# Differential heads of an attention kernel: four row groups and key halves of 384, with copies of keys and queries

## The chip, the cores and the metric

One core of one Trainium2 chip runs the whole program. The metric is the device time of one execution in microseconds (us); a run's time is the median of several executions, and a page or trace of the profile shows one execution of its own.

## The reference

Two layers of a hybrid transformer block over 512 latent and 256 context tokens of width 1024, all float32. In each layer one input projection feeds four groups of attention heads, one output projection follows, and then a mixture of experts (16 experts, two per token, and a shared one). In the second layer context tokens only serve as keys. The change touches the third group, the differential heads: four heads, each with two maps of 32 query and key channels, one value of 64, and a softmax for each map.

```
def diff_mixer(q, k, v, qc, kc, vc, ..., lam_init, ang, want_ctx):
    scale = DIFF_QK_DIM ** -0.5                  # DIFF_QK_DIM = 32
    ...
    o1 = blocked_attend(ql[:, :, :, 0:1], ((kl[:, :, :, 0], vl), (kcx[:, :, :, 0], vcx)), scale)
    o2 = blocked_attend(ql[:, :, :, 1:2], ((kl[:, :, :, 1], vl), (kcx[:, :, :, 1], vcx)), scale)
    out_lat = combine(o1, o2)                    # rms_norm(o1 - lam * o2, subln) * (1 - lam_init)
```

A latent query sees 768 keys (512 latent and 256 context), a context query the 256 context keys. The other groups are grouped-query heads with rotary positions, neighbourhood heads, and latent-compressed heads ("m").

## The kernel before, in words

All engines run programs written out by hand, and semaphores order them. A layer goes through the input projection (`unit`, `nb_unit`), attention, the output projection and the experts.

**Attention** handles one tile of 128 queries after the other: four latent tiles and, in layer 0 alone, two context tiles. A tile has ten steps, in the order of `STEPS` (line 114): d0, g0, d1, n0, d2, m0, d3, n1, g1, m1. Each step scores two softmax rows per query, m = 0 and 1: the two maps of one differential head, or two heads of another group. Their scores go to the PSUM tiles S0 and S1 (two banks of 512 columns each), one for each m.

The loop at line 1496 puts PE's work of step n in this order: `score` of the step (line 1361); units of the neighbourhood projection that are left over (`nb_unit`, first tile only); the value products `values` (line 1440) of an earlier head, by the table `JOBS`; `product` of the step before (line 1415), which transposes its probabilities into the PSUM tile PT, for most heads map 0 here and map 1 at the end of the step; pieces of the output projection of the tile before (`out_piece`); in the first tile, at the steps of `FAR_STEPS`, a product of the modulation weights (`mod_product`, line 1207).

The other engines take their part in the same order of steps. DVE takes the row maxima (`maxima`, line 2192), copies PT of map 0 (`out_product`, line 2251), multiplies outputs, combines the two maps of a differential head (line 2265), and from the third tile of a layer on also does the residual and the second norm of an earlier tile (`x1_sum`, `h2_scale` at line 2292, `h2_shift`). ACT takes the exponentials with their sums (`exps`, line 1086) and copies PT of map 1 (`out_product`, line 1106). `score` waits until both exponentials of the step before are done (`exp_done`); `values` wait for the copies of PT that they multiply (`pt_v`, `pt_s`); a new transpose into PT waits for the copies of the old one.

**Row groups.** Queries and keys of the differential heads lie in `qk`, transposed, 32 channels to a map. Head i has its two maps in rows 64(i mod 2) to 64(i mod 2) + 63 of slots `SL_DQ + i // 2` and `SL_DK + i // 2`, so a matmul of one map works on one group of 32 rows. Before the change:

- d1 and d3 (and d0 and d2 in a layer's first tile) multiply 512 and then 256 keys on the two groups of their rows (line 1407).
- d0 and d2 in later latent tiles multiply the 512 latent keys on groups 0 and 1 (line 1395), and the 256 context keys of both maps on group 3 (line 1398), where rows 96 to 127 of the m heads' slots hold copies. SP makes them with eight DMAs (lines 755 to 759) behind `wait_all_rounds`, and PE waits for them at the second tile (`copies_in`, line 1380).

Every float32 matmul leaves two records of its form in the trace, and two of the weight load; a transpose leaves one.

**SP** issues most DMAs from one queue. Around the change: bias and shifted values, the copies, then the modulation weights 8 to 11 (`mod_load`, line 640) and the output weights (lines 771 to 775). Weight 10 of layer 0 is loaded once the last projection unit is done. In the expert part of layer 0, SP loads the small vectors of layer 1 (`gain_load`, line 678), then the weights of the third expert block (`w_load`, line 857), and on in a loop.

## Time and profile before

| | us |
|---|---|
| median of 3 runs | 1539.6 |
| lowest and highest run | 1537.49, 1541.4 |
| span of the profiled execution | 1533.9 |
| PE busy | 1481.4 (97%) |
| DVE busy | 797.5 (52%) |
| ACT busy | 395.8 (26%) |
| 16 DMA engines, mean rate | 183 GB/s |

The profiled execution's own time is not listed beside its span. The span goes from the first to the last instruction. Engines: PE is TensorE's matrix multiplication, PEld its weight load, DVE VectorE, ACT ScalarE, POOL GpSimd, SP the engine that issues DMAs. A row of the timeline gives a start, a length and, in brackets, the idle time of the engine before it and what ended that. Matmuls are pipelined and their ends are modelled, so lengths overlap; the time that a piece of work takes on PE is read from its start to the start of the next. Attention lies at about 236 to 555 us (layer 0) and 1033 to 1290 us (layer 1).

### The profile page before, as it was taken

The page shows a single profiled execution, that of the slowest core. Times are in us where ns is not written, and L with a number is a line of the kernel's source. Part 1 is how long each engine was busy: PE and PEld are TensorE (multiplying, and loading weights), DVE is VectorE, ACT ScalarE, POOL GpSimd, SP SyncE. Part 2 cuts the span into 40 slices and gives each one's busy share as a digit, 9 for nine tenths or more (in the row PEclk, how much of TensorE's full clock was granted, in tenths as well). Part 3 has the DMA queues.
Part 4 walks back from the last instruction along what each step waited for, and adds up shares of the span by engine and source line. Part 5 has one row for each costly group of instructions (what it writes and reads, how often), then busy time and mean ns, then how long its engine had stood idle before and what let it go on. Part 6 is the DMA issues. An engine that isn't in the chain of part 4 may idle for free.

```text
span 1533.9 us, 24920 instructions
## 1 busy us (share of the span) xinstructions
PE 1481.4 (97%) x9358; PEld 988.3 (64%) x9358; DVE 797.5 (52%) x1758; ACT 395.8 (26%) x895; POOL 305.8 (20%) x457
## 2 busy tenths in 40 slices
PE   5999999999999999999999999999999999999995
PEld 4655445766665568688888554556666666788883
DVE  2323433466676646665554754524667764753335
ACT  1322113355555420000000412113455541000001
POOL 0111101000000000365552111210000000254532
PEclk9999999999999999999999999999999999999998
DMA  9642112640011187699998843113811026589994
GB/s 358 209 160 110 56 44 74 214 158 15 28 43 42 42 293 259 252 329 356 363 360 321 288 176 136 59 56 119 278 38 42 15 81 224 196 311 334 336 364 171
DMA packets 104041, 280.36 MB, mean 183 GB/s; under 512 B 20020, under 2 KB 33884, under 8 KB 94440
## 3 DMA queue, kind: packets, MB, share of 16 engines
q1 hardware_dynamic: 91168, 257.88, 46.9%
q0 software_dynamic: 12192, 21.02, 3.6%
q8 instruction: 63, 1.03, 0.3%
q14 instruction: 34, 0.28, 0.1%
q10 hardware_dynamic: 584, 0.14, 0.0%
HBM read 258.85 MB, written 38.01 MB: 194 GB/s over the span
## 4 chain that ended last, share of the span: by engine, by line
PE 91%; DMA 2%; DVE 2%; issue 2%; ACT 1%; POOL 0%; SPq 0%; DVEq 0%; POOLq 0%; ACTq 0%
PE S L1318 18%; PE S L1704 16%; PE B L1487 9%; PE S L1407 8%; PE S L1715 8%; PE PT L1428 6%; PE B L1464 6%; PE B L1342 3%; PE B L1214 2%; DMA arena<-in_w_mod 2%; PE S L1342 2%; PE S L1571 1%; PE S L1578 1%; PE S L1598 1%; PE PT L1598 1%
## 5 line engine op out<-in xcount | busy, mean ns | idle before, releaser
L1318 PE MATMUL S<-arena 128*128 128x512 f32 (+3 forms) x768 | 296.0, 535 | 2.8 <-ACT arena L979 2.8
L1704 PEld LDWEIGHTS S<-arena 128*128 128x128 f32 x2240 | 257.3, 193 | 19.4 <-issue 19.4
L1704 PE MATMUL S<-arena 128*128 128x128 f32 x2240 | 258.0, 276 | 2.6 <-issue 2.6
L1318 PEld LDWEIGHTS S<-arena 128*128 128x128 f32 x768 | 139.8, 190 | 123.2 <-issue 102.1
L1086 ACT ACTIVATE arena<-S,nmax 128x768 f32<-128x768 f32 (+1 forms) x200 | 154.8, 777 | 145.3 <-DVE nmax L2222 120.8
L1882 POOL DMA_INDIRECT arena<-h,arena x140 | 149.2, 1066 | 161.2 <-DVEq L2518 102.0
L2222 DVE TENSOR_REDUCE nmax<-S 128x1 f32<-128x768 f32 (+1 forms) x168 | 133.2, 826 | 70.4 <-PE S L1407 60.6
L1487 PE MATMUL B<-arena 128*128 128x512 f32 x320 | 153.7, 602 | 0.6 <-DVE arena L2280 0.5
L1407 PE MATMUL S<-arena 64*128 64x256 f32 (+5 forms) x624 | 135.2, 473 | 2.2 <-ACT arena L1086 2.2
L1428 PEld LDWEIGHTS PT<-cst,arena 128*128 128x128 f32 x768 | 87.1, 141 | 65.4 <-issue 51.9
L1715 PE MATMUL S<-arena 128*128 128x512 f32 x280 | 126.0, 592 | 0.0
L1428 PE MATMUL PT<-cst,arena 128*128 128x128 f32 x768 | 114.5, 278 | 5.2 <-issue 4.0
L1106 ACT ACTIVATE arena<-PT 128x768 f32<-128x768 f32 (+3 forms) x100 | 77.6, 776 | 116.7 <-PE PT L1431 63.8
L1139 ACT ACTIVATE arena<-S 128x256 f32<-128x256 f32 x35 | 13.4, 384 | 354.8 <-PE S L1704 322.7
L1464 PE MATMUL B<-arena 128*64 128x128 f32 x1536 | 101.5, 277 | 1.0 <-issue 0.9
L1464 PEld LDWEIGHTS B<-arena 128*64 128x64 f32 x1536 | 83.0, 136 | 29.2 <-issue 25.9
L1850 POOL TENSOR_TENSOR drs<-dvar,halfs 128x2 f32<-128x2 f32 x20 | 14.0, 699 | 427.7 <-DVE dvar L2209 427.7
L1407 PEld LDWEIGHTS S<-arena 64*128 64x128 f32 (+2 forms) x624 | 66.3, 186 | 49.6 <-issue 42.1
L1715 PEld LDWEIGHTS S<-arena 128*128 128x128 f32 x280 | 50.6, 190 | 51.3 <-issue 51.3
L1487 PEld LDWEIGHTS B<-arena 128*128 128x128 f32 x320 | 54.3, 190 | 42.8 <-issue 41.3
L2379 DVE STREAM_TRANSPOSE arena<-arena 128x1024 f32<-128x1024 f32 x34 | 69.3, 2038 | 20.2 <-DMA arena<-h,arena 20.0
L2634 DVE SCALAR_TENSOR_TENSOR arena<-S,arena 128x1024 f32<-128x1024 f32 x33 | 42.4, 1284 | 63.0 <-PE S L1715 55.1
(325 smaller groups left out, 1617.0 us busy)
## 6 DMA issues: line engine op xcount, KB each, us to landing
arena<-in_w_mod SPq DMA_DIRECT2D x24, 2048.0 KB, 10.5
arena<-in_moe_w_gate SPq DMA_DIRECT2D x35, 1024.0 KB
arena<-in_moe_w_up SPq DMA_DIRECT2D x35, 1024.0 KB
arena<-in_moe_w_down SPq DMA_DIRECT2D x35, 1024.0 KB
arena<-in_w_in SPq DMA_DIRECT2D x6, 2048.0 KB, 11.4
arena<-y SPq DMA_DIRECT2D x20, 512.0 KB, 6.7
arena<-mod SPq DMA_DIRECT2D x16, 512.0 KB, 6.8
arena<-in_tokens SPq DMA_DIRECT2D x12, 512.0 KB, 9.4
```

The costliest lines, as they stand in the source:

```text
L1086: act.activation(p_buffer(k, m)[:, 0:nk], (S0, S1)[m][:, c0:c0 + nk], ACT.Exp, bias=nmax[:, 2 * k + m:2 * k + m + 1], accum_out=rsum[:, 2 ...
L1106: act.activation(t_buffer(k, 1)[:, 0:width], PT[:, 0:width], ACT.Copy).then_inc(s["pt_s"], 1)
L1318: mm = pe.matmul(ubank[u % 4][:, c0:PANEL_W[p]], hT[:, k, t * P:(t + 1) * P], panel[p][:, k, c0:], start=k == 0, stop=k == KT - 1)
L1342: mm = pe.matmul(nb_bank(n)[:, 0:c1 - c0], panel[4][:, k, w0:w0 + P], hT[:, k, c0:c1], start=k == 0, stop=k == KT - 1)
L1407: mm = pe.matmul((S0, S1)[m][:, to + c0:to + c1], qk[rows, qs, cols], qk[rows, ks, key0:key0 + c1 - c0], start=True, stop=True)
L1428: tr = pe.transpose(PT[:, c0:c0 + P], p_buffer(k, m)[:, c0:c0 + P], ident)
L1464: mm = pe.matmul(B6[64 * m:64 * m + 64, 0:P], rows[:, 64 * m:64 * m + 64], bufs[m][:, j * P:j * P + P], start=j == 0, stop=j == nk // P - 1)
L1487: mm = pe.matmul(out_bank(l, t, c), OT[t % 2][:, j, :], wout[:, j, c * 512:(c + 1) * 512], start=at_ == 0, stop=at_ == KT - 1)
L1704: mm = pe.matmul(to, wgu[b][:, w, k * DE + h * P:k * DE + (h + 1) * P], XT[b][:, k, :], start=k == 0, stop=k == KT - 1)
L1715: mm = pe.matmul((S0, S1)[b][:, c * 512:(c + 1) * 512], hid[b][:, k * P:(k + 1) * P], wdn[b][:, k, c * 512:(c + 1) * 512], start=k == 0, s ...
L1882: pool.indirect_dma_start(out=xg[b][:, a * D // 4:(a + 1) * D // 4], out_offset=None, in_=h2_d[l].rearrange("t (f c) -> (t f) c", f=4), bo ...
L2222: dve.tensor_reduce(nmax[:, 2 * k + m:2 * k + m + 1], Sm[:, 0:nk], AX.X, ALU.max, negate=True).then_inc(s["neg_max"], 1)
```

## The change

For differential heads of latent tiles, from step d2 of a layer's first tile on (`on_four`), the 768 keys are cut into halves of 384. The first half is multiplied where it was, on the two row groups of the head. The second half is multiplied on the other two groups, which hold copies of the keys' second half and of the queries.

The places of the copies: queries of both slots over the rope tables (`cst`, from "cos64" on, 1024 of 1152 columns); keys of slot 0 over `gains` (384 columns); keys of slot 1 over 256 free columns (`split_keys`) and 128 more behind the attention buffers (`split_keys_end`). So d2 and d3 multiply their second half in 256 and 128 columns, d0 and d1 in one piece. SP makes the copies with ten DMAs instead of eight, 64 rows each. The tables are loaded again for layer 1 in the expert part of layer 0. The wait for copies moves from the second tile to step d2 of the first.

The second half's scores go to columns 512 to 895 of S0 and S1, that is, to their second banks; `halves_of` reads the two runs of 384 for the maximum and the exponential. Both maps signal DVE with one increment of 2.

The diff, cut to its core:

```
+HALF = NTOK // 2
+FOUR_FROM = 4
...
-        take(P * 2)
+        split_keys = take(P * 2)
...
+        split_keys_end = take(P)
+        d_queries = [cst[:, at["cos64"][0] + SEQ * p:at["cos64"][0] + SEQ * (p + 1)] for p in range(2)]
+        gains_flat = gains.rearrange("p h c -> p (h c)")
+        d_keys = [[(0, HALF, gains_flat)], [(0, 2 * P, split_keys), (2 * P, HALF, split_keys_end)]]
+        D_COPIES = 2 * 2 + 2 * sum(len(parts) for parts in d_keys)
...
+        def on_four(t, k):
+            return STEPS[k][0] == "d" and t < TL and (t > 0 or k >= FOUR_FROM)
+
+        def halves_of(a):
+            return a.rearrange("p (a c) -> p a c", a=2)[:, :, 0:HALF]
...
-                for i in (0, 2):
-                    for m in range(2):
-                        rows, to = slice(32 * m, 32 * m + 32), SL_MK + i + m
-                        sp.dma_start(qk[96:P, to, 0:SEQ], qk[rows, SL_DQ + i // 2, 0:SEQ]).then_inc(copies_in, 16)
-                        sp.dma_start(qk[96:P, to, SEQ:NTOK], qk[rows, SL_DK + i // 2, SEQ:NTOK]).then_inc(copies_in, 16)
+                for p in range(2):
+                    for r in range(2):
+                        rows, to = slice(64 * r, 64 * r + 64), slice(64 - 64 * r, P - 64 * r)
+                        sp.dma_start(d_queries[p][to], qk[rows, SL_DQ + p, 0:SEQ]).then_inc(copies_in, 16)
+                        for c0, c1, keys in d_keys[p]:
+                            sp.dma_start(keys[to, 0:c1 - c0], qk[rows, SL_DK + p, HALF + c0:HALF + c1]).then_inc(copies_in, 16)
...
                 if l == 0:
                     gain_load(1)
+                    sp.dma_start(cst[:, at["cos64"][0]:at["sin32"][1]], cst_d[:, at["cos64"][0]:at["sin32"][1]]).then_inc(tables_in, 16)
                     w_load(2, 1)
...
-                        act.activation(p_buffer(k, m)[:, 0:nk], (S0, S1)[m][:, c0:c0 + nk], ACT.Exp, bias=nmax[:, 2 * k + m:2 * k + m + 1],
+                        to, src = p_buffer(k, m)[:, 0:nk], (S0, S1)[m][:, c0:c0 + nk]
+                        if on_four(t, k):
+                            to, src = to.rearrange("p (a c) -> p a c", a=2), halves_of((S0, S1)[m])
+                        act.activation(to, src, ACT.Exp, bias=nmax[:, 2 * k + m:2 * k + m + 1],
...
-                    if n == NS * (g(0) + 1):
-                        pe.wait_ge(copies_in, 16 * 10 * (l + 1))
+                    if n == NS * g(0) + FOUR_FROM:
+                        pe.wait_ge(copies_in, 16 * (2 + D_COPIES) * (l + 1))
...
-                    if kind == "d" and i % 2 == 0 and 1 <= t < TL:
+                    if on_four(t, k):
                         for m in range(2):
                             rows, ks, qs = maps[m]
-                            pe.matmul((S0, S1)[m][:, 0:SEQ], qk[rows, qs, cols], qk[rows, ks, 0:SEQ], start=True, stop=True)
-                        for m in range(2):
-                            copy = qk[96:P, SL_MK + i + m, :]
-                            mm = pe.matmul((S0, S1)[m][:, SEQ:NTOK], copy[:, cols], copy[:, SEQ:NTOK], start=True, stop=True)
+                            pe.matmul((S0, S1)[m][:, 0:HALF], qk[rows, qs, cols], qk[rows, ks, 0:HALF], start=True, stop=True)
+                        for c0, c1, keys in d_keys[i // 2]:
+                            for m in range(2):
+                                rows = slice(64 - r0 + 32 * m, 96 - r0 + 32 * m)
+                                mm = pe.matmul((S0, S1)[m][:, SEQ + c0:SEQ + c1], d_queries[i // 2][rows, cols], keys[rows, 0:c1 - c0], start=True, stop=True)
                         mm.then_inc(s["scored"], 2)
                         return
...
-                    if l == 0 and u == 5:
-                        dve.wait_ge(tables_in, 16)
+                    if u == 5:
+                        dve.wait_ge(tables_in, 16 * (l + 1))
...
+                        elif on_four(t, k):
+                            dve.tensor_reduce(nmax[:, 2 * k + m:2 * k + m + 1], halves_of(Sm), AX.XY, ALU.max, negate=True).then_inc(s["neg_max"], 1)
```

The order of PE's instructions at steps d1 and d2 of a latent tile behind the first, before (S is S0 and S1, PT the transposes, B the values and output pieces):

```order
L1407 MATMUL S<-arena 128x512 x2
L1407 MATMUL S<-arena 128x256 x2
L1428 MATMUL PT<-cst,arena 128x128 x6
L1487 MATMUL B<-arena 128x512 x2
L1428 MATMUL PT<-cst,arena 128x128 x6
...
L1428 MATMUL PT<-cst,arena 128x128 x6
L1395 MATMUL S<-arena 128x512 x2
L1398 MATMUL S<-arena 128x256 x2
L1464 MATMUL B<-arena 64x128 x12
```

and the same place in the changed kernel:

```order
L1420 MATMUL S<-arena 128x384 x2
L1424 MATMUL S<-gains,cst 128x384 x2
L1454 MATMUL PT<-cst,arena 128x128 x6
L1513 MATMUL B<-arena 128x512 x2
L1454 MATMUL PT<-cst,arena 128x128 x6
...
L1454 MATMUL PT<-cst,arena 128x128 x6
L1420 MATMUL S<-arena 128x384 x2
L1424 MATMUL S<-arena,cst 128x256 x2
L1424 MATMUL S<-arena,cst 128x128 x2
L1490 MATMUL B<-arena 64x128 x12
```

Only the score matmuls differ; what stands before and behind them keeps its place. On SP, between the shifted values and the modulation weights, there stood before

```order
L753 DMA arena<-arena 64x3x256
L758 DMA arena<-arena 32x512 [waits round_v,round_s]
L759 DMA arena<-arena 32x256
L758 DMA arena<-arena 32x512
L759 DMA arena<-arena 32x256
L758 DMA arena<-arena 32x512
L759 DMA arena<-arena 32x256
L758 DMA arena<-arena 32x512
L759 DMA arena<-arena 32x256
L645 DMA arena<-in_w_mod 128x8x512 [waits mod_mm] x2
```

and there stand now

```order
L773 DMA arena<-arena 64x3x256
L778 DMA cst<-arena 64x512 [waits round_v,round_s]
L780 DMA gains<-arena 64x384
L778 DMA cst<-arena 64x512
L780 DMA gains<-arena 64x384
L778 DMA cst<-arena 64x512
L780 DMA arena<-arena 64x256
L780 DMA arena<-arena 64x128
L778 DMA cst<-arena 64x512
L780 DMA arena<-arena 64x256
L780 DMA arena<-arena 64x128
L665 DMA arena<-in_w_mod 128x8x512 [waits mod_mm] x2
```

so the modulation weights stand two DMAs further back in the queue.

## Rows read from the trace of the kernel before

**Rows 1.** The page: the span, the chain by engine, one group of weight loads (busy, mean ns).

```profile
span 1533.9 us, 24920 instructions
...
PE 91%; DMA 2%; DVE 2%; issue 2%; ACT 1%; POOL 0%; SPq 0%; DVEq 0%; POOLq 0%; ACTq 0%
...
L1407 PEld LDWEIGHTS S<-arena 64*128 64x128 f32 (+2 forms) x624 | 66.3, 186 | 49.6 <-issue 42.1
```

**Rows 2.** PE's timeline, second and third tile of layer 0 (start us, length us, records).

```profile
324.90 1.56 PE L1407 MATMUL S<-arena 32*128 32x512 f32 x8
326.39 0.88 PE L1428 MATMUL PT<-cst,arena 128*128 128x128 f32 x6
...
329.27 0.85 PE L1428 MATMUL PT<-cst,arena 128*128 128x128 f32 x6 [0.29 <-issue]
...
334.46 0.70 PE L1395 MATMUL S<-arena 32*128 32x512 f32 x2
...
335.53 1.53 PE L1464 MATMUL B<-arena 128*64 128x128 f32 x24
...
344.79 1.56 PE L1407 MATMUL S<-arena 32*128 32x512 f32 x8 [0.24 <-ACT arena L1086]
...
349.57 0.82 PE L1428 MATMUL PT<-cst,arena 128*128 128x128 f32 x6
...
367.75 0.70 PE L1395 MATMUL S<-arena 32*128 32x512 f32 x2
```

**Rows 3.** PE's timeline, a score of 256 keys in a context tile.

```profile
485.02 0.70 PE L1407 MATMUL S<-arena 32*128 32x256 f32 x4
485.66 0.44 PE L1428 MATMUL PT<-cst,arena 128*128 128x128 f32 x2
```

**Rows 4.** The timeline of ACT and weight loads: copies of PT and what follows them.

```profile
269.53 0.81 ACT L1106 ACTIVATE arena<-PT 128x768 f32<-128x768 f32 x1 [1.88 <-PE PT L1428]
...
334.56 0.81 ACT L1106 ACTIVATE arena<-PT 128x768 f32<-128x768 f32 x1 [0.47 <-PE PT L1428]
...
367.86 0.92 ACT L1106 ACTIVATE arena<-PT 128x896 f32<-128x896 f32 x1 [2.33 <-PE PT L1431]
...
368.84 0.45 PEld L1464 LDWEIGHTS B<-arena 128*64 128x64 f32 x8 [0.36 <-issue]
```

**Rows 5.** DVE's timeline behind d1, second and third tile of layer 0.

```profile
326.49 1.82 DVE L2222 TENSOR_REDUCE nmax<-S 128x1 f32<-128x768 f32 x2 [1.33 <-PE S L1407]
328.23 0.95 DVE L2251 COPY arena<-PT 128x768 f32<-128x768 f32 x1
...
378.67 1.28 DVE L2292 SCALAR_TENSOR_TENSOR arena<-arena,h2s 128x1024 f32<-128x1024 f32 x1
380.09 1.82 DVE L2222 TENSOR_REDUCE nmax<-S 128x1 f32<-128x768 f32 x2
```

**Rows 6.** PE's timeline, first tile of layer 0.

```profile
269.43 1.56 PE L1407 MATMUL S<-arena 32*128 32x512 f32 x8
...
272.96 1.95 PE L1214 MATMUL B<-arena,cs 128*32 128x128 f32 x64
...
297.33 3.53 PE L1214 MATMUL B<-arena,cs 128*32 128x128 f32 x64 [2.32 <-DMA arena<-in_w_mod]
```

**Rows 7.** Groups by line and form: maxima over 256 (busy us, mean ns).

```profile
L2222 DVE TENSOR_REDUCE nmax<-S 128x1 f32<-128x256 f32 x40 | 15.2, 419 | 6.4 <-PE S L1407 6.3
```

**Rows 8.** Stretches: PE, PEld, DVE, ACT, POOL busy (x), granted clock, DMA share, GB/s.

```profile
297.40:301.00 3.60, 3.60 (x66) 3.22 (x67) 0.10 (x1) 0.00 (x0) 0.00 (x0) 0.53 1.01 234
641.00:649.00 8.00, 8.00 (x52) 6.09 (x51) 6.32 (x5) 0.38 (x1) 3.23 (x5) 1.00 0.25 65
```

**Rows 9.** The timeline of SP's DMA issues, layer 0.

```profile
235.79 0.59 SPq L758 DMA_DIRECT2D arena<-arena  x1
...
285.36 0.54 SPq L645 DMA_DIRECT2D arena<-in_w_mod  x1
```

**Rows 10.** DMA issues by name: count, size, median us to landing.

```profile
arena<-arena SPq DMA_DIRECT2D x4, 192.0 KB, 3.6
```

More of the change, by code:

```diff
@@ L364, in program @@
         h2b = xa
+        split_keys_end = take(P)
+        d_queries = [cst[:, at["cos64"][0] + SEQ * p:at["cos64"][0] + SEQ * (p + 1)] for p in range(2)]
+        assert at["cos64"][0] + 2 * SEQ <= at["sin32"][1]
+        gains_flat = gains.rearrange("p h c -> p (h c)")
+        d_keys = [[(0, HALF, gains_flat)], [(0, 2 * P, split_keys), (2 * P, HALF, split_keys_end)]]
+        D_COPIES = 2 * 2 + 2 * sum(len(parts) for parts in d_keys)
         take = region(WIN_END)
```

## Prediction

> **What bounds the kernel now.** I read the page first: TensorE (PE) carries 91% of the chain that ended last [rows 1], so a microsecond taken out of PE's order is worth a microsecond wherever nothing else ends last at that place. The span is 1533.9 us; the profiled execution's own time is not listed, and the median of the runs shown, 1539.6 us, stands 5.7 us above the span. I take the sum off the median. About 0.3% (4.6 us) is what a measurement of this kernel can tell from no change.
>
> Then PE's timeline of one tile, where I read a score of the differential ("d") heads from its own start to the start of what follows it on PE. In d1 two pairs of matmuls run on two row groups, 512 and then 256 columns each: 324.90 to 326.39, 1.49 us; d3 (344.79) is the same [rows 2]. In d2 two matmuls of 512 columns run on two groups and two of 256 one after the other on a third: 334.46 to 335.53, 1.07 us [rows 2]. In the context tile a group takes 256 columns: 485.02 to 485.66, 0.64 us [rows 3]. These lie on one line, 0.21 us + 1.66 ns x the most columns that any group takes (256: 0.64, 512: 1.06, 768: 1.49). So row groups do run beside each other, and a third one cost nothing.
>
> **What the change takes out, gross.** With 384 columns in each of four groups the line gives 0.21 + 0.64 = 0.85 us. Then d1 and d3 lose 0.64 us each, d0 and d2 0.22 us. Six latent tiles (three in each layer) give 6 x 1.72 = 10.3 us, and d2 and d3 of the two first tiles, 768 columns before, 4 x 0.64 = 2.6 us: 12.9 us in all. But a score frees PE only if what follows it is ready. So I look, step by step, at what is late next.
>
> - **d0 (six times): nothing.** After it come the value products of the last grouped head, which need the ACT copy (L1106) of the transposes just before the score. That copy runs from 367.86 for 0.92 us, to 368.78; PE goes on at 368.84, 0.06 us after the copy ends and 1.09 us after the score's start at 367.75 [rows 2, 4]. So the copy ends last already. The bounds are 0 and 0.22; I take 0, by that row.
> - **d2 in the six tiles: 0.09 us each.** The values behind it need the ACT copy from 334.56 to 335.37 [rows 4]; with the same 0.06 us more, PE can start at 335.43 to 335.44 instead of 335.53. Together 0.5 us.
> - **d1 in the tile behind a first tile (two times): 0.64 us.** PE stands 0.29 us before the transposes at 329.27 [rows 2]; it waits for the DVE copy from 328.23 to 329.18, which is queued behind both maxima (326.49, 1.82 us) [rows 5]. This chain starts with the end of the score, and DVE idled 1.33 us before it, so all of it moves by 0.64. Together 1.3 us.
> - **d1 in the two tiles after that (four times): 0.2 us.** There DVE is still in the h2 scaling (L2292, 378.67 + 1.28 = 379.95) when the shorter score would end at 379.35; the maxima, at 380.09 before [rows 5], can start only 0.14 to 0.23 us earlier, and the copy behind them, which PE waits for, likewise. Together 0.8 us.
> - **d3 in the six tiles: 0.64 us.** PE starts it late, by an ACT wait of 0.24 us, so the copies before it have had more time than elsewhere; behind it PE has 3.3 us of transposes and output pieces (344.79 + 1.49 = 346.28 to 349.57) [rows 2] against 1.82 us of maxima, 0.95 us of copy [rows 5] and the 0.1 us from a score's end to the first maximum. Together 3.8 us.
> - **First tiles.** d2 begins at 269.43, and the ACT copy that its successor needs ends at 269.53 + 0.81 = 270.34 [rows 4, 6]; 270.41 instead of 269.43 + 1.49 = 270.92 is 0.5 us, in both layers 1.0. d3 gives 0.64 in layer 1. In layer 0 it gives nothing: PE waits 2.32 us at 297.33 for modulation weights whose load starts at 285.36, ahead of d3 [rows 6, 9], so PE only waits longer.
>
> The sum is 0.5 + 1.3 + 0.8 + 3.8 + 1.0 + 0.6 = 8.0 us.
>
> **What it adds.** d2 and d3 split their second half into 256 and 128 columns on one group. The 512 + 256 of d1 lies on the line, which makes the split free; the other bound is a weight load of 0.186 us [rows 1] behind one pass of 128 columns, by the line 128 x 1.66 / 2 = 0.106 us, so 0.08 not hidden. d2 has the ACT copy over it; d3 pays 0 to 0.08 seven times; I take 0.2 us in all. The maxima and exponentials read two runs of 384: the runs of 768 before also cross two PSUM banks, so I take 0. The upper end treats them as two instructions: 256 elements take 0.42 us [rows 7] and 768 some 0.95 [rows 5], so two of 384 would take 1.1, 0.15 us more a map; on the path of d1 that is 0.3 us, six times 1.8 us. Below nothing is excluded, since the elements stay the same. SP issues ten copies instead of eight, at some 0.6 us each from 235.79 [rows 9]: the last starts near 241.5 and, even with the 3.6 us that copies of 192 KB take to land [rows 10], is in by 246, over 23 us before the new wait at 269.43. Queued behind it on SP is a load of modulation weights, 1.3 us later, whose products stand at 272.96 [rows 6]; even by the 12.0 us from the issue at 285.36 to the product that waited for it [rows 6, 9] it is in by 255. The reload of the rope tables (0.59 MB) goes into a stretch in which the DMA engines were busy 0.25 of the time [rows 8]: 0, at most the 0.6 us of one more issue on SP [rows 9]. The wait on DVE in layer 1 finds it landed long before.
>
> So 8.0 - 0.2 = 7.8 us, and 1539.6 - 7.8 = **1531.8 us**.
>
> **Rivals.**
> 1. *The fourth group overlaps only in part.* The trace has three groups of 32 rows at work and never four. If the fourth cost a third of the way from 0.85 to 1.49, a score would take 1.06 us: d1 gives 0.43 (twice) and 0.2 (four times), d3 0.43 seven times, d2 0.43 in each first tile: 0.9 + 0.8 + 3.0 + 0.9 = 5.6 us, 1534.0. Against it: the third group was free. The Trainium skill, TensorE: Matmul & The Clock Gate, Part 3 (the measured speedups), has four row tiles of K = 32 and N = 512 at 3.07 times the rate of one, not four times. By that rule the estimate for the 0.64 us of streaming is 0.64 x 4 / 3.07 = 0.83, a score 1.04, and the time about that of this rival; no run here shows four tiles yet, and on three the trace does not show such a loss.
> 2. *The fourth group waits for another* (for a read of the new places or a write to the fourth bank). Then two pairs follow each other, 768 columns, 1.49 us: d1 and d3 give nothing, d0 and d2 go from 1.09 and 1.07 to 1.49, 0.41 us twelve times, so **+4.9 us, 1544.5, slower**. It decides from the point at which four groups take more than about 1.3 us. For it speaks only that the trace lacks the case.
> 3. *The softmax takes it back.* If two runs cost what two instructions do, 1.8 us go on the path of d1: 6.0 us gain, 1533.6.
> 4. *All covers are thinner than I read them*: 12.9 us gross less 0.64 (the layer 0 wait) is 12.3, 1527.3. Against it stand the copies of [rows 4].
> That the change does not do what it says is out: in the order of the built program all 28 steps have the four groups.
>
> **Numbers.** Forecast 68%; rival 1 12%, rival 2 6%, rival 3 10%, rival 4 4%. Over all lies a spread of the runs of about 2 us (1537.5 to 1541.4). One more unknown: the product after the 2.32 us wait ran 3.53 us with the granted clock at 0.53 [rows 6, 8], the 1.2 GHz level for nearly all of it; a wait that is 0.64 longer may move or lengthen that stretch, 1.6 us either way. The range, 1528.0 to 1536.0, takes in rivals 1 and 3 and leaves out 2 and most of 4. Faster by over 0.3% (below 1535.0): nearly all of the forecast and of 4, two thirds of 1 and 3, 0.81. Within 0.3%: 0.13. Slower: rival 2, 0.06.
>
> **What would show it.** In the changed profile: a d1 or d3 score followed after 0.85 us (d1: 0.99, held by the ACT copy) and d0 still near 1.09; a PE wait before the later transposes of d1 grown from 0.29 to some 0.6 us in the third and fourth tile; the wait near 297 grown to about 3 us; no PE wait at the new semaphore. Scores of over 1.0 us after which nothing was late would make rival 1 right, 1.49 rival 2, maxima of over 1.0 us rival 3; an unchanged end of attention against its start, or a new DMA wait, would make the whole reading wrong.

## The result and the profile after

| kernel | median, us | lowest and highest | ratio to before, 95% interval |
|---|---|---|---|
| before (4 runs) | 1538.79 | 1537.49, 1541.4 | |
| changed (4 runs) | 1528.01 | 1525.45, 1529.22 | 0.9929 (0.9914 to 0.9944) |

The change made the kernel faster by 10.8 us, 0.7%; the forecast was 7.8 us (1531.8, as a ratio 0.9949), and the median stands on the lower edge of its range. The page after, its first rows and the chain:

```profile
span 1523.6 us, 25055 instructions
...
PE 1467.4 (96%) x9422; PEld 982.4 (64%) x9422; DVE 796.1 (52%) x1758; ACT 396.3 (26%) x895; POOL 307.3 (20%) x457
...
PE 90%; DMA 3%; DVE 3%; issue 2%; ACT 1%; POOL 1%; SPq 0%; DVEq 0%; POOLq 0%; ACTq 0%
```

The span is 10.3 us shorter than before [rows 1], so these two executions show nearly all of the difference of the medians. DVE has all its work left (797.5 before); PE still sets the end. PE's timeline in the second and third tile of layer 0, which answers to [rows 2] (start, length, records; a four-group score has its first halves on L1420, its second on L1424):

```profile
323.19 0.59 PE L1420 MATMUL S<-arena 32*128 32x384 f32 x2
323.20 0.59 PE L1424 MATMUL S<-gains,cst 32*128 32x384 f32 x2
...
324.25 0.85 PE L1454 MATMUL PT<-cst,arena 128*128 128x128 f32 x6
...
326.97 0.85 PE L1454 MATMUL PT<-cst,arena 128*128 128x128 f32 x6 [0.15 <-issue]
...
342.39 0.59 PE L1420 MATMUL S<-arena 32*128 32x384 f32 x2 [0.24 <-ACT arena L1111]
...
343.26 0.88 PE L1454 MATMUL PT<-cst,arena 128*128 128x128 f32 x6
...
364.73 0.59 PE L1420 MATMUL S<-arena 32*128 32x384 f32 x2
...
365.85 1.53 PE L1490 MATMUL B<-arena 128*64 128x128 f32 x24 [0.20 <-issue]
...
379.63 0.85 PE L1454 MATMUL PT<-cst,arena 128*128 128x128 f32 x6 [0.52 <-issue]
```

The reader is to see: the first pair on two groups (323.19) and the second on the other two (323.20) start together; d3 (342.39) is followed after 343.26 - 342.39 = 0.87 us instead of 1.49, d1 (323.19) after 1.06; d0 (364.73) only after 1.12, as long as before, with 0.20 us of idle time ahead of the values; and the wait behind d1 is 0.15 us in the second tile and 0.52 in the third. The maxima, by line and form (busy, mean ns), cost the same for two runs of 384 (L2248) as for one of 768 (L2250):

```profile
L2250 DVE TENSOR_REDUCE nmax<-S 128x1 f32<-128x768 f32 x72 | 67.0, 954 | 38.3 <-PE S L1433 38.3
L2248 DVE TENSOR_REDUCE nmax<-S 128x1 f32<-128x768 f32 x56 | 51.0, 952 | 16.5 <-PE S L1424 16.5
```

Now the first tiles. Of the changed kernel: the modulation products 10 and 11 of layer 0 and 10 of layer 1, what follows the last of them on PE (1080.92), the small 128x2 products ahead of m0 and m1 in layer 1 (L1416), and the granted clock of the stretch around the first product 10 (the figure behind the busy times of the five engines). A product of the modulation weights is counted by the weight that it multiplies, so product 10 waits for the load of weight 10:

```profile
295.72 1.96 PE L1239 MATMUL B<-arena,cs 128*32 128x128 f32 x64 [1.54 <-DMA arena<-in_w_mod]
...
309.64 1.95 PE L1239 MATMUL B<-arena,cs 128*32 128x128 f32 x64 [1.44 <-DMA arena<-in_w_mod]
...
1066.70 0.28 PE L1416 MATMUL S<-cst,arena 128*128 128x2 f32 x2
...
1079.03 1.96 PE L1239 MATMUL B<-arena,cs 128*32 128x128 f32 x64
1080.92 0.87 PE L1454 MATMUL PT<-cst,arena 128*128 128x128 f32 x6
...
1086.79 0.35 PE L1416 MATMUL S<-cst,arena 128*128 128x2 f32 x2
```
```profile
294.00:300.00 6.00, 4.46 (x83) 3.15 (x79) 1.64 (x8) 2.40 (x5) 0.00 (x0) 1.00 1.02 228
```

And the kernel before in layer 1, where the same product is cut in two by a stall, with the DMA queues in 1084 to 1087.5 us:

```profile
1072.44 0.28 PE L1391 MATMUL S<-cst,arena 128*128 128x2 f32 x2
...
1085.33 1.29 PE L1214 MATMUL B<-arena,cs 128*32 128x128 f32 x38
1087.30 1.06 PE L1214 MATMUL B<-arena,cs 128*32 128x128 f32 x26 [0.67 <-issue]
1088.29 0.87 PE L1428 MATMUL PT<-cst,arena 128*128 128x128 f32 x6
...
1094.16 0.35 PE L1391 MATMUL S<-cst,arena 128*128 128x2 f32 x2
```
```profile
q1 hardware_dynamic: 231, 0.88, 98.5%
q8 instruction: 1, 0.02, 2.5%
```

In layer 0 the wait of 2.32 us and the half-clock stretch behind it [rows 6, 8] became a wait of 1.54 and full clock (1.00); a new wait of 1.44 us stands at product 11. In layer 1 a stall of 0.67 us inside product 10 is gone; with it, the product had kept PE from 1085.33 to 1088.29, 2.96 us, and the unbroken one keeps it 1.89. The queue's row says what came ahead of that stall: one block of instructions, 16 KB, was fetched in that window (1084.56 to 1085.98 in the trace; PE stood still from 1086.63 to 1087.30).

**A ledger.** PE makes the 128x2 product twice in a tile, ahead of m0 and of m1 (the "k5" and "k9" anchors of the expectations), and nothing in it was changed; the distance between two of them measures what lies between. From m0 to m1 in layer 1's first tile it is 1094.16 - 1072.44 = 21.72 us by these rows before and 20.09 after. Four sections (the table takes the start of the first of the two records):

- **A**: m0 of the first tile to m0 of the second, layer 0 (d3 of the first tile, products 10 and 11; d0, d1, d2 of the second).
- **B**: on to m1 of the fourth tile, layer 0.
- **C**: m0 to m1 of the first tile, layer 1 (d3, product 10).
- **D**: on to m1 of the fourth tile, layer 1.

The forecast's terms for them: A 0.73 (d1 0.64, d2 0.09), B 3 x 0.64 + 2 x 0.29 = 2.50, C 0.64, D 2.50 + 0.73 = 3.23. Change against the first trace of before, us:

| kernel | A | B | C | D | ratio, 95% interval |
|---|---|---|---|---|---|
| changed, first trace | -2.13 | -2.53 | -1.63 | -3.26 | 0.9929 (0.9914 to 0.9944) |
| before, again | -0.35 | +0.01 | +0.17 | +0.01 | 0.9997 (0.9989 to 1.0006) |
| changed, again | -2.42 | -2.54 | -1.63 | -3.25 | 0.9941 (0.9924 to 0.9957) |
| four groups behind the first tiles only | -1.04 | -2.52 | +0.92 | -3.25 | 0.9956 (0.9942 to 0.9971) |
| the same, first tiles in six matmuls | -2.49 | -2.52 | -1.06 | -3.24 | 0.9942 (0.9928 to 0.9955) |
| before, d2 and d3 in six matmuls | -1.74 | +0.06 | -1.07 | +0.08 | 0.9991 (0.9981 to 1.0001) |
| before, 16 instructions at the start | -0.75 | 0.00 | +0.66 | +0.01 | 0.9997 (0.9985 to 1.0010) |
| changed, 240 instructions at the start | -2.31 | -2.53 | -1.63 | -3.26 | 0.9934 (0.9918 to 0.9950) |
| before, tiny products at d2 and d3 | -1.73 | +1.21 | -0.82 | +1.47 | 1.0010 (0.9999 to 1.0020) |
| changed, h2 scaling behind d1 | -2.63 | -2.50 | -1.63 | -3.22 | 0.9929 (0.9915 to 0.9944) |
| changed, ACT copy split | -2.79 | -3.27 | -1.62 | -4.32 | 0.9920 (0.9906 to 0.9935) |
| the same, h2 scaling behind n0 | -2.62 | -3.83 | -1.63 | -4.89 | 0.9912 (0.9897 to 0.9927) |
| the same, in latent tiles alone | -3.06 | -3.83 | -1.63 | -4.88 | 0.9917 (0.9903 to 0.9931) |

B and D come out as forecast to 0.03 us. A and C hold 1.4 and 1.0 us more: that is nearly the whole difference to the forecast, and the question of the first experiments. A is also the section that varies most from trace to trace: with the forecast's terms taken off, the four kernels without added matmuls in the first tiles (before, before again, four groups behind the first tiles only, before with 16 instructions) stand at 0 to -0.75, the ten others at -1.4 or below, so its 1.4 us are a rough figure.

### The profile page after: what moved, and what is told of

Read it like the earlier page. It is cut to its first block, busy times and chain, and to the rows that moved or that the text cites. A ratio compares the mean times of both kernels' runs of the same rounds, so it can differ in the third digit from the quotient of the medians.

```text
span 1523.6 us, 25055 instructions
## 1 busy us (share of the span) xinstructions
PE 1467.4 (96%) x9422; PEld 982.4 (64%) x9422; DVE 796.1 (52%) x1758; ACT 396.3 (26%) x895; POOL 307.3 (20%) x457
## 4 chain that ended last, share of the span: by engine, by line
PE 90%; DMA 3%; DVE 3%; issue 2%; ACT 1%; POOL 1%; SPq 0%; DVEq 0%; POOLq 0%; ACTq 0%
PE S L1343 19%; PE S L1730 17%; PE B L1513 9%; PE S L1741 8%; PE S L1433 6%; PE PT L1454 6%; PE B L1490 6%; PE B L1367 3%; DMA arena<-in_w_mod 2%; PE B L1239 2%; PE S L1367 2%; PE S L1597 1%; PE S L1420 1%; PE S L1604 1%; PE PT L1624 1%
## 5 line engine op out<-in xcount | busy, mean ns | idle before, releaser
L1433 PE MATMUL S<-arena 64*128 64x256 f32 (+4 forms) x496 | 110.2, 464 | 0.5 <-ACT arena L1111 0.5
L2250 DVE TENSOR_REDUCE nmax<-S 128x1 f32<-128x768 f32 (+1 forms) x112 | 82.2, 763 | 44.7 <-PE S L1433 44.6
L1433 PEld LDWEIGHTS S<-arena 64*128 64x128 f32 (+2 forms) x496 | 55.4, 187 | 37.1 <-issue 34.0
```

The costliest lines, as they stand in the source:

```text
L1433: mm = pe.matmul((S0, S1)[m][:, to + c0:to + c1], qk[rows, qs, cols], qk[rows, ks, key0:key0 + c1 - c0], start=True, stop=True)
L2250: dve.tensor_reduce(nmax[:, 2 * k + m:2 * k + m + 1], Sm[:, 0:nk], AX.X, ALU.max, negate=True).then_inc(s["neg_max"], 1)
```

## Experiments

### Both kernels once more

Before, unchanged: 

> The kernel before, unchanged, executed and traced once more. Theory A (the forecast's own steps are right; about 2.4 us of the gain that the traces show beyond them are waits outside the d scores, which land differently in every execution): the d scores, the value products and transposes repeat to 0.05 us each, but the waits outside them do not: the 3.41 us at half clock behind the product near 297 us, the 0.67 us stall inside the product near 1087 us, the 0.75 us wait on VectorE at 859.93 us or the wait-free read of h near 565 us differ in at least one place, by 0.5 us or more. Theory B (those 2.4 us belong to the change): all four places are as in the first trace to 0.1 us. Time within 0.15% of the kernel before under both.

Changed, unchanged: 

> The changed kernel once more. Theory A: ratio to before 0.993 to 0.995 (the forecast's 8.0 us is 0.9948); six tiles gain 6.5 us in the trace again (1.3 in the tile behind a first tile, 0.95 in each of the next two), the first tiles' scores 1.5 us again, and the rest of the difference of the spans comes out other than 2.4 us by at least 0.5. Theory B: ratio 0.993 and the rest of the difference again 2.4 us, with the wait at the product near 296 us at 1.5 us and no half clock behind it. Theory C (d0 and d2 give more than 0 and 0.09): a step from the d0 score to the next product under 1.0 us.

B and D repeat to 0.02 us. The second trace of before shows the half clock at product 10 and the stall again (rows of PE's timeline below); the changed kernel again shows neither, with C again -1.63. By the letter of the expectations theory A came out in part: in the second trace of before the wait on VectorE at 859.93 us is missing, and the product at half clock ran 2.70 us instead of 3.53, so the waits outside the scores do land differently, and theory B's 0.1 us was too narrow. But these differences come to 0.35 us in A and 0.17 in C, and both traces of the changed kernel lie 1.6 us or more off both traces of before, in A and in C, where the forecast has 0.73 and 0.64: so the extra belongs to the change. Theory C fell (the d0 step is 1.12 us again). Before again:

```profile
298.67 2.70 PE L1214 MATMUL B<-arena,cs 128*32 128x128 f32 x64 [2.01 <-DMA arena<-in_w_mod]
...
1087.92 1.06 PE L1214 MATMUL B<-arena,cs 128*32 128x128 f32 x26 [0.83 <-issue]
```

Time alone could not have told: this second ratio of the changed kernel, 0.9941, holds the forecast's 0.9949 in its interval, the first does not.

### Four groups only behind the first tiles

```diff
-FOUR_FROM = 4
+FOUR_FROM = NS
```

> Four groups only in the six tiles behind the first ones; d2 and d3 of the two first tiles stay on two groups as before. Theory A: the six tiles give 6.5 us (6 x 0.09 for d2, 2 x 0.6 and 4 x 0.23 for d1, 6 x 0.62 for d3), so the ratio to before is 0.9958 give or take 0.001 for the waits that land differently; slower than the changed kernel by the first tiles' 1.5 us. Theory B (the first tiles' earlier scores also remove the half-clock stretch and the stall, 2.4 us): slower than the changed kernel by about 3.5 us, and the half-clock stretch near 297 us and the stall near 1087 us are back.

B and D stay, and A and C lose their extra: half clock and a stall, of 1.59 us, are back. These are theory B's signs; the ratio, 0.9956, lies where A and B both allow it. PE's timeline of this run, products 10 of both layers:

```profile
297.69 2.96 PE L1239 MATMUL B<-arena,cs 128*32 128x128 f32 x64 [1.98 <-DMA arena<-in_w_mod]
...
1086.22 1.72 PE L1239 MATMUL B<-arena,cs 128*32 128x128 f32 x50 [1.59 <-issue]
```

### Six matmuls, without and with four groups

What of the first tile's change does it? The page shows a side of the change that the forecast left out: PE has 9422 matmul and as many weight-load instructions instead of 9358, because a d2 or d3 score is six matmuls instead of four. So d2 and d3 got six matmuls on their two (or three) groups, with no four-group score in the first kernel, and none in the first tiles of the second (there with `t == 0` in the first line, on top of the run before):

```diff
+                    if k in (4, 6) and t < TL:
+                        chunks = [(c0, c0 + 256) for c0 in range(0, nk, 256)]
...
-                            pe.matmul((S0, S1)[m][:, 0:SEQ], qk[rows, qs, cols], qk[rows, ks, 0:SEQ], start=True, stop=True)
+                            for c0, c1 in chunks[:-1] if k == 4 else [(0, SEQ)]:
+                                pe.matmul((S0, S1)[m][:, c0:c1], qk[rows, qs, cols], qk[rows, ks, c0:c1], start=True, stop=True)
```

> The kernel before, no score on four groups; only its d2 and d3 scores in latent tiles are written as six matmuls instead of four (chunks of 256 columns), so that TensorE has as many instructions, in the same places, as in the changed kernel. Theory D (the gain beyond the forecast's steps comes from where the 16 KB blocks of TensorE's instructions are fetched, which the added matmuls move): the block fetched at 293.6 us in the kernel before, beside the tail of the modulation load, is fetched near 286 us as in the changed kernel; the load is in 8.2 us after its first packet instead of 9.2; the wait at the product near 297 us is 1.2 to 1.5 us instead of 2.0 to 2.3, with no half clock behind it; and the stall of 0.7 to 0.8 us inside the product near 1087 us is gone. That is 1.4 + 0.8 = 2.2 us less outside the d scores, and ratio 0.9985 to before if the smaller chunks cost nothing. Theory E (the earlier end of the first tile's shorter scores does it): nothing of this, half clock and stall as before, ratio 1.000.

> Four groups in the six tiles behind the first ones, as in the earlier run, and the first tiles' d2 and d3 on two groups but in six matmuls of 256 columns, so that the instructions stand where they do in the changed kernel. Theory D: the half clock near 297 us and the stall near 1087 us (1.59 us in the earlier run of this form) are gone; the six tiles give 6.5 us, the moved fetches 2.2 to 2.4, together 8.8 us: ratio 0.9943. Theory E: half clock and stall as in the earlier run, ratio 0.9956.

Products 10 in PE's timeline of before in six matmuls:

```profile
298.42 1.96 PE L1214 MATMUL B<-arena,cs 128*32 128x128 f32 x64 [1.36 <-DMA arena<-in_w_mod]
...
1085.41 1.95 PE L1214 MATMUL B<-arena,cs 128*32 128x128 f32 x64
```

No half clock, no stall: A -1.74 and C -1.07 without one score on four groups, and -2.49 (that is -1.8 beside the 0.7 of d1 and d2) and -1.06 in the other. The chunks cost nothing (B +0.06). The blocks moved as expected: the one fetched at 293.63 us before is fetched at 288.55 (286.50 on the clock of the first trace, since all stands 2.05 us later here). But the load of product 10 took 8.9 us from its first to its last packet, not the 8.2 named (9.3 before), so the fetch beside the load's tail is at most part of why it lands sooner. The ratios are 0.9991 and 0.9942 where 0.9985 and 0.9943 were expected; the first interval holds 1, so it is the sections that show the effect here, not the time.

### Where the instructions must stand

Is it their number, counted from the program's start? 16 instructions in the kernel before (four more idle products near 20 us), 240 in the changed one (60 tiny products ahead of the first load):

```diff
-                            idle_products(6)
+                            idle_products(6 + 4 * (n == 2))
```
```diff
+                    for _ in range(60):
+                        pe.matmul(S1[0:32, 0:32], cs[:, 0, :], cs[:, 0, :], start=True, stop=True)
```

> The kernel before with all its scores as they were; TensorE alone has four more idle products near 20 us, where it waits for weights anyway. These are 16 instructions, as many as the six-matmul form added up to the product near 297 us. Theory D (the place of the instructions, not the scores, decides): the block that was fetched at 293.6 us is fetched near 286 to 288 us, the product near 297 us waits 1.0 to 1.5 us instead of 2.0 to 2.3 and runs at full clock (1.96 us), and the time is 1 to 2 us below the kernel before: ratio 0.999. Theory F (shorter chunks of 256 or the score's form do it): wait, half clock and stall as in the kernel before, ratio 1.000.

> The changed kernel with 60 tiny products more on TensorE at the very start, while it waits for the first weights: 240 instructions, which with the 16 of the two first d scores make one whole block of 256, so that the product near 297 us lies in its block as in the kernel before. Theory D: the four-group scores still give their 8.0 us, but the wait at that product is 1.8 to 2.3 us again and a half-clock stretch of 3.41 us follows; the start may be later by up to a few us, which is read off at the first anchors and left out. Theory F: wait of 1.3 to 1.5 us and no half clock, as in the changed kernel.

Theory D fails as it counted, by the place of the instructions from the program's start. Products 10 in PE's timeline of before with 16 instructions more, and the stretch around the first with its clock:

```profile
299.39 2.08 PE L1214 MATMUL B<-arena,cs 128*32 128x128 f32 x64 [2.27 <-DMA arena<-in_w_mod]
...
1088.42 1.28 PE L1214 MATMUL B<-arena,cs 128*32 128x128 f32 x34 [1.33 <-issue]
```
```profile
297.00:302.50 5.50, 3.23 (x76) 2.76 (x75) 1.58 (x8) 1.56 (x5) 0.00 (x0) 1.00 1.03 220
```

The fetch stays where it was in the code (295.12 us) and the stall stays. The changed kernel with 240 more keeps A and C, though its wait is as long as before (products 10 and 11 of layer 0):

```profile
297.98 1.95 PE L1239 MATMUL B<-arena,cs 128*32 128x128 f32 x64 [2.21 <-DMA arena<-in_w_mod]
311.06 1.95 PE L1239 MATMUL B<-arena,cs 128*32 128x128 f32 x64 [0.60 <-DMA arena<-in_w_mod]
```

Two things follow. The half clock does not hang on the wait's length alone: it came behind 2.32, 2.01 and 1.98 us and not behind 2.27 and 2.21. And A does not hang on product 10 alone: product 11 waits for its own load, 0.60 us here and 1.44 in the changed kernel, and starts in both at nearly the same place (34.3 and 34.5 us behind the 128x2 product ahead of the first m0).

Then the same number of instructions at the same places, and the scores left alone:

```diff
+                    if t < TL and k in (4, 6):
+                        for m in range(2):
+                            pe.matmul((S0, S1)[m][0:32, 0:32], cs[:, 0, :], cs[:, 0, :], start=True, stop=True)
```

> The kernel before with its scores as they were, and in front of each d2 and d3 score of a latent tile two tiny products (32 columns, overwritten by the score): as many added instructions as in the six-matmul form, in the same places, but no score in another form. Theory G (a block's place counts from somewhere inside the attention code, so only instructions added there move it, not those at the start): the stall inside the product near 1087 us is gone, as in the six-matmul runs, and the first tile of layer 0 is 1.2 to 1.5 us shorter from its k5 anchor to that of the second tile; the 16 pairs cost up to 0.1 us each where nothing covers them, so the time is 0 to 2.5 us below before. Theory F (the form of the scores does it, not the number of instructions): stall of 0.6 to 1.6 us as in the four runs with four matmuls, first tile of layer 0 as before, time 0 to 2 us above before.

Products 10 of this run:

```profile
296.37 1.95 PE L1214 MATMUL B<-arena,cs 128*32 128x128 f32 x64 [0.76 <-DMA arena<-in_w_mod]
...
1085.08 1.95 PE L1214 MATMUL B<-arena,cs 128*32 128x128 f32 x64
```

These are theory G's signs: no stall, A -1.73, C -0.82 (with 0.24 for the pair at d3). The pairs cost 0.24 us each, not 0.1 (B: +1.21 for five of them), which eats the gain: 1.0010. So it is the number of instructions in the first tiles' code, not the four groups, that takes the stall out of C and some 1.4 us out of A. Over all traces the stall stood in the four without added instructions in the first tiles (0.67, 0.83, 1.59, 1.33 us) and in none of the ten others. The fetches part the traces in the same way. In layer 1 a block's fetch starts 12.1 to 12.4 us behind the 128x2 product ahead of m0 in those four, just before product 10, and 7.3 to 8.3 us behind it in the ten; in layer 0 it is 17.6 to 18.3 against 10.9 to 11.4. And in all four PE goes on 2.7 to 2.9 us after the fetch's start, whatever the stall's length. That ties the stall to the fetch; what PE waits for in the 1.3 us or more behind the end of the block's packet, why instructions at the program's start do not count, and by which way the loads of products 10 and 11 land sooner, stays open.

### The covers

A cover is work of another engine that ends last behind a score and so hides what a shorter score would give. The forecast gave d0 nothing and d1 in the third and fourth tile 0.2 us, for such covers. First that of d1: VectorE's h2 scaling, moved behind the maxima and the copy of the d1 step.

```diff
                         out_product(*divmod(n - 1, NS))
+                    if t >= 2 and k == 2:
+                        h2_scale(t - 2)
...
-                    if t >= 2 and k == 1:
-                        h2_scale(t - 2)
```

> The changed kernel, with VectorE's scaling of h2 (1.28 us) moved behind the maxima and the copy of the d1 step, in the third and fourth tile of a layer. If d1 gives little there only because VectorE is still in that scaling (the forecast's term of 0.2 us against 0.64), the wait before the later transposes of d1 falls from 0.52 to about 0.15 us, and the kernel gains 4 x 0.37 = 1.5 us on the changed one: ratio to before some 0.001 lower. Rival: the scaling now delays the reciprocal and the combination behind it, VectorE is late at the next place by the same amount and nothing is gained; then the wait shrinks but another of 0.3 to 0.4 us appears within the next two steps.

PE's timeline, third tile of layer 0, the later transposes of d1 and the d2 score:

```profile
380.41 0.85 PE L1454 MATMUL PT<-cst,arena 128*128 128x128 f32 x6 [0.15 <-issue]
...
386.04 0.59 PE L1420 MATMUL S<-arena 32*128 32x384 f32 x2 [0.38 <-ACT arena L1111]
```

This is the rival, to the number: the wait behind d1 fell from 0.52 to 0.15, and 0.38 us appeared at d2. B and D gain nothing. The reading is that VectorE's chain from d1's maxima to n0's maxima sets the pace there, and the scaling still stood in it; the last experiments test it.

Then the cover of d0 and d2: ScalarE's copy, split at 384 columns.

```diff
+                    c0 = 0
+                    if k in (2, 8) and t < TL:
+                        c0 = HALF
+                        act.activation(t_buffer(k, 1)[:, 0:c0], PT[:, 0:c0], ACT.Copy).then_inc(s["pt_h"], 1)
-                    act.activation(t_buffer(k, 1)[:, 0:width], PT[:, 0:width], ACT.Copy).then_inc(s["pt_s"], 1)
+                    act.activation(t_buffer(k, 1)[:, c0:width], PT[:, c0:width], ACT.Copy).then_inc(s["pt_s"], 1)
...
+                        if halves and j == HALF // P:
+                            pe.wait_ge(s["pt_s"], s_evacs(l, t, k) + 1)
```

> The changed kernel, with ScalarE's copy ahead of the values behind d0 and behind d2 split in two at 384 columns; TensorE starts the values on the first half. If that copy is what ends last there (the forecast's reason for giving d0 nothing and d2 0.09 us), the step from the d0 score to the values falls from 1.12 to 0.85 us and from the d2 score from 0.97 to 0.85: 6 x 0.27 + 6 x 0.12 = 2.3 us less than the changed kernel, ratio to before 0.9915 to 0.993. Rival: the next step's copy or maxima are late by as much, as happened when the h2 scaling was moved (a wait of 0.37 us went at d1 and one of 0.38 came at d2): then the steps shrink but the tile does not.

The d0 step of the third tile, in PE's timeline and in ACT's:

```profile
365.91 0.59 PE L1424 MATMUL S<-arena 32*128 32x384 f32 x2
...
366.76 1.53 PE L1499 MATMUL B<-arena 128*64 128x128 f32 x24
```
```profile
366.01 0.49 ACT L1134 ACTIVATE arena<-PT 128x384 f32<-128x384 f32 x1 [2.33 <-PE PT L1461]
366.40 0.59 ACT L1135 ACTIVATE arena<-PT 128x512 f32<-128x512 f32 x1
```

The d0 step is 0.85 us now, and each tile gains 0.36 us (B -3.27 for -2.53, D -4.32 for -3.25: 1.8 us over five tiles; A has the sixth). The copy was what ended last, and nothing took its place.

Last, both: the split copy, and the h2 scaling behind n0's output product, past the whole chain, with the shift one step later.

```diff
+                    if 2 <= t < nt and k == 3:
+                        h2_scale(t - 2)
...
-                    if t >= 2 and k == 1:
+                    if t == nt and k == 1:
                         h2_scale(t - 2)
-                    if t >= 2 and k == 3:
+                    if 2 <= t < nt and k == 4:
                         h2_shift(t - 2)
```

> The changed kernel with the split ScalarE copy of the earlier run (0.37 us less in each of six tiles), and the h2 scaling moved past the whole chain from d1 to d2: VectorE does it after the output product of step n0, and the h2 shift one step later. If VectorE's chain from d1's maxima to n0's maxima sets the pace there (the reading behind the 0.2 us term for d1 in the third and fourth tile), the 0.52 us wait behind d1 falls to 0.15 and no new wait comes at d2: 4 x 0.37 = 1.5 us less than with the split copy alone, ratio 0.991. Rival: the shift, one step later, makes VectorE late for the maxima of m0 and the 0.24 us wait before d3 grows by 0.3 to 0.4: nothing gained.

And the same with the moved calls only where `2 <= t < TL`:

```diff
-                    if 2 <= t < nt and k == 3:
+                    if 2 <= t < TL and k == 3:
...
-                    if t == nt and k == 1:
+                    if t >= max(TL, 2) and k == 1:
...
-                    if 2 <= t < nt and k == 4:
+                    if t >= 2 and k == (4 if t < TL else 3):
```

> As the run before (split ScalarE copy, h2 scaling behind n0's output product), but the scaling and the shift are moved in the third and fourth tile of a layer alone; in the two context tiles of layer 0, whose steps are shorter, they stay where they were. In the run before each context tile became 0.62 us longer from its k5 to its k9 anchor. If the moved shift did that, both tiles are as short again as in the changed kernel (no difference between those anchors to 0.05 us), the latent tiles keep their 0.28 us each, and the time is some 1.2 us below the run before: ratio 0.990 to 0.991. Rival: the loss in the context tiles has another cause and stays.

PE's timeline of the first of them: the later transposes of d1, the d3 score of the third tile, and a score of a context tile.

```profile
380.48 0.84 PE L1458 MATMUL PT<-cst,arena 128*128 128x128 f32 x6 [0.15 <-issue]
...
395.87 0.59 PE L1424 MATMUL S<-arena 32*128 32x384 f32 x2 [0.33 <-ACT arena L1111]
...
492.06 0.70 PE L1437 MATMUL S<-arena 32*128 32x256 f32 x4 [0.86 <-ACT arena L1111]
```

The 0.37 us behind d1 are gained and none comes back at d2; 0.09 do at d3 (0.33 for 0.24), so 0.28 us a tile (B -3.83 for -3.27). In the context tiles the moved calls cost 0.62 us each (the 0.86 us wait); left where they were in those, the loss is 0.01 there and B and D stay. The last kernel's median was 1522.79 us and its span 1521.3, the shortest of all. The ratios 0.9912 and 0.9917 do not tell the two apart, and the expected 0.990 to 0.991 was not reached by the second. Both lie below the changed kernel's 0.9929 and 0.9941, though the intervals overlap; it is B and D that show the gain on it.

## Why the forecast was right, and where it was wrong

The mechanism that was forecast held and gave its 8.0 us; what was forecast at 7.8 in all came out at 10.8, and the step that failed is "What it adds", below.

- **Four groups at 0.85 us**: right. 0.85 to 0.87 us wherever nothing is late, on the line of two and three groups. Rival 1's 1.06 us and rival 2's 1.49 are not what these float32 scores show. Nor is the estimate of 1.04 worked out from the Trainium skill, TensorE: Matmul & The Clock Gate, Part 3 (3.07 times for four row tiles); the measurement decides.
- **The covers**: right, each by its own sign. d0 nothing (step 1.12), d2 0.10, d1 0.6 and 0.23, d3 0.62, the first tiles' d2 0.45 each, layer 1's first d3 0.62 (0.56 by the start of product 10). Against the sum of 8.0 us, B, D, the six-tile part of A (0.7), the d3 part of C (0.56) and 2 x 0.45 give 2.53 + 3.26 + 0.7 + 0.56 + 0.9 = 7.95. The experiments that took two covers away freed what they hid, one at once and one only when the whole chain was passed.
- **Small costs**: put at nothing, and rightly, for the two-run maxima (952 ns against 954) and exponentials (898 ns a time over 768 against 897 before), so rival 3 is out. For the split on d3 0.2 us was taken; by 0.87 us against the line's 0.85 it is 0.02 a score, 0.1 us over seven. Nothing waits at the new semaphore.
- **The step that failed is "What it adds"**, and with it the term "d3 in layer 0's first tile: nothing, PE only waits longer". The six-matmul scores were priced by the time of a weight load alone; that they are 128 more instructions on PE, which are fetched in blocks, was put at nothing without a reason. In layer 1 the stall inside product 10, which the forecast does not name, was worth 1.07 us (2.96 to 1.89) and is gone. In layer 0 the wait at product 10 did not grow to 3 us, as said, but fell to 1.54, and the half-clock stretch, left as "1.6 us either way", vanished; product 11's load then ended last, so 1.4 us came of it. These 2.4 us are what the forecast lacks. That the median still touches the range is luck: its lower end rests on no reading of these two gains.
- Elsewhere the two first spans differ by a gain of 0.36 us between the layers beside d2's 0.45, a loss of 0.29 after attention and one of 0.18 ahead of the first tile's d2: small, and not the same in the repeated traces.

## What to carry to other kernels

Read what ends last behind each step before crediting a faster one: of 12.9 us gross, 8.0 came, and the cover of every step was in the trace. A change of a few instructions moves where an engine's code is fetched, and here 2.4 us, a third of the effect meant, came with that; where a fraction of a per cent is asked, write the old work with the new number of instructions and measure that too. When a cover is moved, move it past the whole chain that is late, or the wait only turns up two steps on.

## What the hardware did that was not expected

- **Instruction blocks.** The packet of a 16 KB block took 1.3 to 1.4 us in layer 1, and a run of quick 128x128 products (64 records in 1.95 us) stood still for 0.67 to 1.59 us behind one, until 2.7 to 2.9 us after the fetch's start. The Trainium skill, Runtime: NRT & Kernel Launch, Instruction fetch mechanics, has blocks of 16 KiB (256 instructions) fetched while the engine works and calls the cost mostly hidden. The block's size agrees; by the reading above it was not hidden in four of the fourteen traces at this place.
- **The clock.** PE ran at the 1.2 GHz level behind a wait of 1.98 us in one kernel (four groups behind the first tiles only: 2.96 us for a product of 1.95, granted clock 0.77 from 295 to 301.5 us) and at the 2.4 GHz level behind 2.27 us in another (before with 16 instructions: granted clock 1.00).
- **Four row groups in float32** cost at most 0.02 us a score over the line of two and three groups (0.85 to 0.87 us against 0.21 us + 384 x 1.66 ns = 0.85).
